# First tile of a streaming-encoder kernel: all of K before the halo's norm, constants requested later, the next tile's x staged a step ahead

## The chip, the cores and the metric

The kernel runs on the 8 cores of one Trainium2 chip; each core does half of one of four prompt streams (4,096 frames) and four of the 32 running streams, with no talk between the cores. The metric is the device time of the slowest core, in microseconds.

## The reference

One pre-norm layer of a hybrid encoder (D = 2048, 8 heads of 128, FFN width 5632). What each core computes:

```python
xn = rms_norm(x, norm_mix_g)
q, k, v, u, vb, ga, gb = split(xn @ w_in)                 # 9216 columns
a = band_attention(q, k, v)       # own 64-frame chunk and the 8 before it, bias by distance
s = gelu(u) * (causal(w_s) @ rms_norm(gelu(vb)) + b_s)    # 128-frame chunks, 8 groups
x = x + (sigmoid(ga) * (a @ w_a) + sigmoid(gb) * (s @ w_b)) @ w_out
h = causal_conv3(rms_norm(x) @ w_up)                      # 2 x 5632 columns
x = x + (gelu(h_gate) * h_val) @ w_down
y = rms_norm(x, norm_final_g)
```

Outputs are y for the prompt and the sample frames, the newest K and V rows, the gating values and the convolution's last rows.

## The kernel before

Activations lie transposed, features on partitions and frames along the row. A core walks over eight tiles of 512 frames (loop over `i` at the end of `build`). Tile 0 carries 66 columns more (64 sample frames and 2 frames of left context, tensor `xTe`), so that its rows are 578 wide and its matmuls are cut in two sets of 289 columns (`XS0`); the other tiles use one set of 512. Tile 0 also needs K and V of the 576 frames before the core's first one, the halo: `hst` is its x, `xnH` its normed x.

A tile goes: vb, u, the spatial gate, Q, K, V and attention, merge, out-projection, FFN; tile 0 does K and V first (`kv_first`). The FFN runs in two halves: up-projection of groups 0 to 5 and their down-projection, then groups 6 to 10 and theirs. A group is 4 columns of 128 features, each with a gate and a value part; the convolution runs behind on DVE and ACT (`ConvPipe`). A step of the up-projection is two feature columns with both parts, 64 matmuls of 512 columns, or in tile 0 128 of 289; a step of the down-projection is two output columns.

Weights come in blocks of up to 128 x 4096 (`wload`) through a ring of five buffers, seven in tile 0's FFN. In the first use a block is read in f32 from `wblk` by a casting DMA of the POOL queue; by the rule in `keeps` it is stored in bf16 to `wscr` in tile 0, 1 or 2, and from then on read from there by SP.

There is no scheduler that reorders: each engine executes its instructions in the order in which the code is written, and `Sched.finish` adds the waits (a read waits for the last writer of its keys, a write for the readers). So a wait holds up all that stands behind it on its engine, DMA issues included. `Region` lets buffers overlap: `wbd` and `xnH` lie in x's region RX, the bias table `TB` in RT under `xTe`, and the staging buffer `xst` in RA behind the FFN's slots (two slots in tile 0, where the rest holds the convolution's sample state; four later).

Around the change: the setup before the loop (from line 453) loads x, xe, the halo and the constants on SP, computes the norm of x (`Stats`, squares on ACT and DVE, column sums on PE, Ln and Exp on ACT, products on DVE), then of the halo, and prepares bias table, masks and gate weights through the six temporaries `tmpf`. `kv_first` does four K columns, the halo of these four, then column and halo in turn. `next_norm` reads the next tile's x twice: once in the second up-projection for the sum of squares (squares on ACT), once in the second down-projection for the product (DVE). It issues the loads where they are used, on the ACT queue for `i` below 3 and on POOL from there.

Of the kernel before, what the change touches and what calls it, by code (L numbers as in the profile page):

```python
# [13 lines left out]
NH = 8  # L14
HALO = 576
# [192 lines left out]
def build(n_main=8, do_ext=True):  # L208
    nc = bass.Bass("TRN2", target_bir_lowering=False)
    S = Sched(nc)  # L210
# [23 lines left out]
    mk_d = din("mk", [128, 640])  # L234
# [92 lines left out]
    VR = sb("VR_sb", [128, 8, 1024], BF16)  # L327
    NTMP = 6
# [128 lines left out]
    for k in range(16):  # L457
        S.dma("sp", hst[:, k, :], xT_d[k * 128:(k + 1) * 128, 0:HALO], reads=(), writes=RA.keys(("hst", k)), sem=("hst", k))
# [69 lines left out]
    sth = Stats([(0, 288), (288, 288)])  # L528
    for k in range(16):
        for q in range(2):  # L530
            sth.chunk(q, hst[:, k, 288 * q:288 * q + 288], RA.keys(("hst", k)), "act")
    sth.end()
    for k in range(16):
        S.op("dve", lambda e, k=k: e.scalar_tensor_tensor(xnH[:, k, :], hst[:, k, :], gcols[:, k:k + 1], rinv[:, 0:HALO],
                                                          ALU.mult, ALU.mult),
             reads=RA.keys(("hst", k)) + ["gcols"] + RI, writes=RX.keys(("xnH", k)))
# [10 lines left out]
    S.dma("sp", tb_s, TB[:].rearrange("p h m -> p (h m)"), reads=TBALL, writes=["tb_s"], sem="tbst")
    setup_load(tmpf[:, 0, 0:128], hones_d, [("tmpf", 0)])
    S.op("act", lambda e: e.copy(honesb[:], tmpf[:, 0, 0:128]), reads=[("tmpf", 0)], writes=["honesb"])
    setup_load(tmpf[:, 3, 0:128], triu_d, [("tmpf", 3)])  # L550
    for g in range(NH):
        t = 4 + (g % 2)
        S.dma("sp", tmpf[:, t, 0:128], wsT_d[g], reads=(), writes=[("tmpf", t)], sem=("tmpf", t))
        S.op("dve", lambda e, g=g, t=t: e.tensor_tensor(wsT[:, g, :], tmpf[:, t, 0:128], tmpf[:, 3, 0:128], ALU.mult),
             reads=[("tmpf", t), ("tmpf", 3)], writes=["wsT"])
# [3 lines left out]
    S.op("pool", lambda e: e.memset(wbd[:], 0.0), writes=KWBD)
    for s_ in range(4):  # L560
        S.dma("sp", wbd[16 * s_:16 * s_ + 16, :, 16 * s_:16 * s_ + 16], wsT[0:16, :, 0:16], reads=["wsT"] + KWBD,
              writes=[("wbdl", s_)], sem="wbdl", total=True)
    setup_load(TBn[0:64, :], tbn_d, KTBN)
    setup_load(tmpf[0:64, 0, 0:512], mkn_d, [("tmpf", 0)])
    S.op("dve", lambda e: e.tensor_tensor(TBn[0:64, :], TBn[0:64, :], tmpf[0:64, 0, 0:512], ALU.add),
         reads=KTBN + [("tmpf", 0)], writes=KTBN)
# [358 lines left out]

    def kv_first(sets, state, chunk, wq):

        for c0 in (0, 2):
            for c in (c0, c0 + 1):
                run_all(chunk("k", c))  # L930
            if c0 == 2:
                for c in range(4):
                    run_all(k_halo(wq[("k", c // 2)], c))
        for c in range(4, 8):
            run_all(chunk("k", c))
            run_all(k_halo(wq[("k", c // 2)], c))
        for hf in range(2):
            run_all(v_half(hf, 0, True, False))
# [250 lines left out]
    def ffn(sets, first, side):  # L1189
# [5 lines left out]
        for (ga0, ga1) in ((0, 6), (6, 11)):  # L1195
            for ga in range(ga0, ga1):
                for c2 in range(0, 4, 2):
# [25 lines left out]
                    if ga0 == 6:  # L1223
                        side("up")
# [53 lines left out]
    def next_norm(i, nst, queue):  # L1278

        col = HALO + 512 * i  # L1280
        cnt = {"n": 0}

        def load(k):
            s_ = cnt["n"] % nst
            cnt["n"] += 1
            S.dma(queue, xst[:, s_, :], xT_d[k * 128:(k + 1) * 128, col:col + 512], reads=(), writes=RA.keys(("xst", s_)),
                  sem=("xst", queue, s_))
            return s_

        def up():  # L1290
            stt = Stats([(0, 512)])
            for k in range(16):
                s_ = load(k)
                stt.chunk(0, xst[:, s_, :], RA.keys(("xst", s_)), "act")
                if k % 2 == 1:
                    yield "up"
            yield "up"
            while True:
                r = yield "wait"
                if r == "mid":  # L1300
                    break
            stt.end()

        gen = up()
        next_k = {"k": 0}
        state = {"done": False}

        def side(what):
            if what == "up":
                if not state["done"] and next(gen) == "wait":  # L1310
                    state["done"] = True
            elif what == "mid":
                while not state["done"]:
                    if next(gen) == "wait":
                        state["done"] = True
                try:
                    gen.send("mid")
                except StopIteration:
                    pass
            else:  # L1320
                for _ in range(3):
                    k = next_k["k"]
                    if k >= 16:
                        return
                    next_k["k"] += 1
                    s_ = load(k)
                    S.op("dve", lambda e, k=k, s_=s_: e.scalar_tensor_tensor(
                        xn[:, k, 0:512], xst[:, s_, :], gcols[:, k:k + 1], rinv[:, 0:512], ALU.mult, ALU.mult),
                        reads=RA.keys(("xst", s_)) + ["gcols", RI[0]], writes=[("xn", k)])
        return side  # L1330

    wl = None
    for i in range(n_main):
        first = i == 0
        sets = XS0 if first else XS
        if first:
            state = {"have": set(), "v1": True}
            chunk, wq = qk_maker(sets, 0, False, state)
            kv_first(sets, state, chunk, wq)
# [19 lines left out]
        side = next_norm(i + 1, 2 if first else 4, "act" if i < 3 else "pool") if i + 1 < n_main else (lambda what: None)  # L1359
# [111 lines left out]
```

How the kernel before makes its waits and increments, by code:

```python
        def run(e, eng):  # L160
            es = eng_sem[e]
            for op in self.ops[e]:
                for sem, val in op.waits:
                    eng.wait_ge(sem, val)
                ins = op.fn(eng)
                if op.signal:
                    ins.then_inc(es, 1)
                if op.dma_key is not None:
                    ins.then_inc(dma_sem[op.dma_key], 16)
            if e == "sp":
                for sem, val in final_waits:
                    eng.wait_ge(sem, val)
```

## Time and profile before

| | us |
|---|---|
| median of 3 runs (7954.83 to 8901.42) | 7957.94 |
| the profiled execution, device time | 7940.01 |
| its span (core 1, slowest; the cores lie from 7902.6 to 7938.5) | 7938.5 |
| PE busy | 7257.4 (91%) |
| DVE busy | 3158.9 (40%) |
| ACT busy | 2076.9 (26%) |
| POOL busy | 294.7 (4%) |

The highest of the three runs was disturbed and is not used. The profile's times are from the first instruction of core 1. PE, DVE, ACT, POOL are the matmul, vector, scalar and general engines; SP only issues DMAs. A queue (SPq, ACTq, POOLq) is the issue of a DMA on that engine; q0 is the software queue that POOL feeds, q1 and q10 the hardware queues of SP and ACT. "Idle before" names what an engine waited for last. The granted clock is TensorE's, 1.00 for 2.4 GHz and 0.50 for 1.2 GHz.

### The profile page before, as it was taken

The page shows a single profiled execution, that of the slowest core. Times are in us where ns is not written, and L with a number is a line of the kernel's source. Part 1 is how long each engine was busy: PE and PEld are TensorE (multiplying, and loading weights), DVE is VectorE, ACT ScalarE, POOL GpSimd, SP SyncE. Part 2 cuts the span into 40 slices and gives each one's busy share as a digit, 9 for nine tenths or more (in the row PEclk, how much of TensorE's full clock was granted, in tenths as well). Part 3 has the DMA queues.
Part 4 walks back from the last instruction along what each step waited for, and adds up shares of the span by engine and source line. Part 5 has one row for each costly group of instructions (what it writes and reads, how often), then busy time and mean ns, then how long its engine had stood idle before and what let it go on. Part 6 is the DMA issues. An engine that isn't in the chain of part 4 may idle for free.

```text
span 7938.5 us, 105151 instructions; the slowest of 8 cores (7902.6 to 7938.5 us)
## 1 busy us (share of the span) xinstructions
PE 7257.4 (91%) x36913; PEld 3557.9 (45%) x36913; DVE 3158.9 (40%) x5486; ACT 2076.9 (26%) x4614; POOL 294.7 (4%) x496
## 2 busy tenths in 40 slices
PE   5869987889978899889999899999999899999998
PEld 3447765434433444334444444444444444444443
DVE  2222835323442234432445226532445226432445
ACT  1321412222231222312223313322223313322222
POOL 0000000000000000000000000000000000000000
PEclk8979998999988999999999999999999999999999
DMA  7578985558967478663445344553445344453443
GB/s 182 120 147 166 168 159 113 182 131 196 195 166 200 118 199 205 180 201 117 165 154 192 132 164 146 168 191 117 160 160 192 123 160 145 170 200 130 153 155 133
DMA packets 260531, 1281.09 MB, mean 161 GB/s; under 512 B 32688, under 2 KB 38448, under 8 KB 158512
## 3 DMA queue, kind: packets, MB, share of 16 engines
q1 hardware_dynamic: 186304, 964.99, 35.7%
q0 software_dynamic: 54960, 276.59, 20.2%
q10 hardware_dynamic: 18752, 32.78, 1.4%
q8 instruction: 307, 5.03, 0.3%
q14 instruction: 208, 1.70, 0.1%
HBM read 1351.36 MB, written 165.86 MB: 191 GB/s over the span
## 4 chain that ended last, share of the span: by engine, by line
PE 75%; DMA 13%; DVE 6%; issue 3%; ACT 2%; SPq 1%; DVEq 0%; ACTq 0%; POOL 0%; POOLq 0%
PE ps L388 75%; DMA xst_sb<-xT 5%; DMA wbuf_sb<-wblk 3%; DMA wbuf_sb<-wscr 3%; DVE tmpf_sb L1128 2%; SPq L93 1%; DVE xT_sb L1261 1%; DVE tmpf_sb L1214 1%; DMA tmpf_sb<-mk 1%; ACT tmpf_sb L818 0%; DVE tmpf_sb L674 0%; DMA VC_sb<-cv 0%; DVE tas_sb L1155 0%; DMA wscr<-wbuf_sb 0%; ACT tmpf_sb L1122 0%
## 5 line engine op out<-in xcount | busy, mean ns | idle before, releaser
L388 PE MATMUL ps<-xn_sb,wbuf_sb 128*128 128x512 bf16 (+1 forms) x19968 | 4139.1, 365 | 110.0 <-DMA wbuf_sb<-wscr 72.6
L388 PEld LDWEIGHTS ps<-xn_sb,wbuf_sb 128*128 128x128 bf16 x19968 | 1952.0, 98 | 2145.3 <-issue 185.0
L388 PE MATMUL ps<-act_sb,wbuf_sb 128*128 128x512 bf16 (+2 forms) x10552 | 2190.7, 364 | 119.4 <-DMA wbuf_sb<-wblk 88.7
L388 PEld LDWEIGHTS ps<-act_sb,wbuf_sb 128*128 128x128 bf16 x10552 | 1026.9, 98 | 1220.6 <-issue 162.5
L1128 DVE SCALAR_TENSOR_TENSOR tmpf_sb<-tmpf_sb,convp_sb 128x512 f32<-128x512 f32 x1408 | 1051.9, 748 | 315.1 <-ACT tmpf_sb L1120 163.0
L1214 DVE TENSOR_TENSOR tmpf_sb<-ps,rinv_sb 128x512 f32<-128x512 f32 (+2 forms) x792 | 499.9, 631 | 566.1 <-PE ps L388 556.2
L1088 DVE TENSOR_TENSOR tmpf_sb<-ps,tmpf_sb 128x512 f32<-128x512 f32 (+1 forms) x288 | 181.4, 639 | 1147.1 <-PE ps L388 1116.3
L1122 ACT ACTIVATE tmpf_sb<-tmpf_sb,convp_sb 128x512 f32<-128x512 f32 x704 | 571.4, 812 | 0.7
L1120 ACT COPY tmpf_sb<-hist_sb 128x2 f32<-128x2 f32 x704 | 134.4, 191 | 1565.0 <-DVE tmpf_sb L1214 1564.8
L388 PE MATMUL ps<-wbuf_sb,xn_sb 128*128 128x512 bf16 (+1 forms) x2112 | 489.7, 389 | 38.8 <-DVE tmpf_sb L674 34.3
L1247 DVE TENSOR_TENSOR xT_sb<-ps,xT_sb 128x512 f32<-128x512 f32 (+2 forms) x288 | 180.7, 631 | 833.8 <-PE ps L388 830.4
L842 DVE SCALAR_TENSOR_TENSOR tmpf_sb<-ps,TB_sb 128x128 f32<-128x128 f32 (+3 forms) x512 | 249.0, 491 | 588.6 <-PE ps L388 505.2
L1083 ACT ACTIVATE tmpf_sb<-ps 128x512 f32<-128x512 f32 (+1 forms) x288 | 154.4, 556 | 1208.6 <-PE ps L388 1208.6
L845 ACT ACTIVATE pbf_sb<-tmpf_sb 128x128 bf16<-128x128 f32 (+3 forms) x512 | 239.2, 469 | 433.2 <-DVE tmpf_sb L842 378.4
L388 PE MATMUL ps<-pbf_sb,onesD_sb 128*128 128x512 bf16 (+2 forms) x464 | 151.6, 376 | 214.4 <-ACT pbf_sb L486 74.9
L388 PEld LDWEIGHTS ps<-wbuf_sb,xn_sb 128*128 128x128 bf16 (+1 forms) x2112 | 209.7, 100 | 289.2 <-issue 63.6
L1183 DVE TENSOR_TENSOR act_sb<-tmpf_sb 128x512 bf16<-128x512 f32 x352 | 243.5, 692 | 34.0 <-DVE tmpf_sb L1128 2.3
L1132 ACT ACTIVATE tmpf_sb<-tmpf_sb 128x512 f32<-128x512 f32 x352 | 222.2, 631 | 108.0 <-DVE tmpf_sb L1128 106.8
L388 PE MATMUL ps<-pbf_sb,VR_sb 128*128 128x128 bf16 (+3 forms) x512 | 159.6, 312 | 84.8 <-ACT tmpf_sb L819 50.1
L486 ACT ACTIVATE pbf_sb<-xT_sb 128x512 bf16<-128x512 f32 x136 | 85.3, 630 | 548.6 <-DVE xT_sb L1247 410.5
L93 POOL DMA_DIRECT2D wbuf_sb<-wblk x246 | 130.5, 532 | 2460.9 <-PE ps L388 2301.3
L1109 DVE TENSOR_TENSOR xT_sb<-ps,xT_sb 128x512 f32<-128x512 f32 (+2 forms) x144 | 91.1, 632 | 282.4 <-PE ps L388 280.7
(131 smaller groups left out, 2701.3 us busy)
## 6 DMA issues: line engine op xcount, KB each, us to landing
wbuf_sb<-wscr SPq DMA_DIRECT2D x549, 1024.0 KB, 5.5
wbuf_sb<-wblk POOLq DMA_DIRECT2D x143, 1024.0 KB, 13.5
wscr<-wbuf_sb SPq DMA_DIRECT2D x84, 1024.0 KB, 9.1
wbuf_sb<-wscr SPq DMA_DIRECT2D x94, 768.0 KB, 4.7
wbuf_sb<-wscr SPq DMA_DIRECT2D x94, 640.0 KB, 4.6
wbuf_sb<-wscr SPq DMA_DIRECT2D x84, 512.0 KB, 5.5
xT_sb<-xT SPq DMA_DIRECT2D x144, 256.0 KB, 8.7
y<-xT_sb SPq DMA_DIRECT2D x128, 256.0 KB, 4.4
```

What stands on the lines that cost most here:

```text
L93: op = self._add(eng, lambda e, out=out, in_=in_: e.dma_start(out=out, in_=in_), reads, writes)
L388: S.op("pe", lambda e: e.matmul(out, lhsT, rhs, start=start, stop=stop, skip_group_check=skip), reads=reads, writes=pk(b))
L842: S.op("dve", lambda e: e.scalar_tensor_tensor(tmpf[:, t, 0:nq], ps[sbk][:, 0:nq], 60.0, TB[:, h, m0:m0 + nq], ALU.min, ALU.add), reads=pk ...
L845: S.op("act", lambda e: e.activation(pbf[:, p, 0:nq], tmpf[:, t, 0:nq], AF.Exp), reads=[("tmpf", t)], writes=[("pb", p)])
L1083: S.op("act", lambda e, b=b, t=t, n=n: e.activation(tmpf[:, t, 0:n], ps[b][:, 0:n], AF.Sigmoid), reads=pk(b), writes=[("tmpf", t)])
L1088: S.op("dve", lambda e, b=b, t=t, n=n: e.tensor_tensor(tmpf[:, t, 0:n], ps[b][:, 0:n], tmpf[:, t, 0:n], ALU.mult), reads=pk(b) + [("tmpf", ...
L1122: S.op("act", lambda e: e.activation(tmpf[:, ta, 0:512], tmpf[:, th, 2:514], AF.Identity, bias=convp[:, c, 3:4], scale=convp[:, c, 2:3]), ...
L1128: S.op("dve", lambda e, tap=tap: e.scalar_tensor_tensor(tmpf[:, ta, 0:512], tmpf[:, th, tap:tap + 512], convp[:, c, tap:tap + 1], tmpf[:, ...
L1132: S.op("act", lambda e: e.activation(tmpf[:, ta, 0:512], tmpf[:, ta, 0:512], AF.Gelu), reads=[("tmpf", ta)], writes=[("tmpf", ta)])
L1183: S.op("dve", lambda e: e.tensor_tensor(act[:, slot, 0:512], tmpf[:, t0, 0:512], tmpf[:, ta, 0:512], ALU.mult), reads=[("tmpf", t0), ("tmp ...
L1214: S.op("dve", lambda e, th=th, b=b, a=a, m=m, off=off: e.tensor_tensor(tmpf[:, th, 2 + a:2 + a + m], ps[b][:, off:off + m], rinv[:, a:a + ...
L1247: S.op("dve", lambda e, ap=ap, b=b, off=off, m=m: e.tensor_tensor(ap, ps[b][:, off:off + m], ap, ALU.add), reads=pk(b) + ky, writes=ky)
```

## The change

1. In the setup the halo's loads and the whole preparation of constants go; only x, xe, gcols, BS and convp are loaded there. Four K weight blocks are requested at once before `kv_first`; the halo's 16 loads are put behind the second of them (`reads=[("wb", 1)]`), the constants' loads behind all four. The constants no longer pass through `tmpf` but lie side by side in `stage` and `mkn4`, which use the bytes of V's slots 3 to 7.
2. `kv_first` does all eight K columns of the 578 own columns, then the halo's norm (squares on ACT and DVE in turn), then the eight halo columns; the constants' arithmetic stands behind the second halo column.
3. `next_norm` keeps two counters. A new call at the end of the first step of group 6 ("start") issues as many loads as there are buffers; each later step uses two, and then issues two more. In the down-projection a step uses three (two in tile 0) and refills. All loads are on the ACT queue, in every tile.

```diff
@@ setup @@
-    for k in range(16):
-        S.dma("sp", hst[:, k, :], xT_d[...], reads=(), writes=RA.keys(("hst", k)), sem=("hst", k))
...
-    setup_load(TB[:], tbg_d.rearrange("h r m -> r h m"), TBALL)
-    setup_load(tmpf[:, 1, 0:512], mk_d[:, 0:512], [("tmpf", 1)])
...
+    def halo_load():
+        for k in range(16):
+            S.dma("sp", hst[:, k, :], xT_d[k * 128:(k + 1) * 128, 0:HALO], reads=[("wb", 1)], ...)
+    def constants_load():
+        setup_load(TB[:], tbg_d.rearrange("h r m -> r h m"), TBALL)
+        setup_load(stage[:, 0:640], mk_d, KST + [("sg", 0)])
...
+    def constants():
+        for h in range(NH):
+            S.op("dve", lambda e, h=h: e.tensor_tensor(TB[:, h, :], TB[:, h, :], stage[:, 0:640], ALU.add), ...)
...
@@ kv_first @@
-        for c0 in (0, 2):
-            for c in (c0, c0 + 1):
-                run_all(chunk("k", c))
-            if c0 == 2:
-                for c in range(4):
-                    run_all(k_halo(wq[("k", c // 2)], c))
-        for c in range(4, 8):
+        for c in range(8):
             run_all(chunk("k", c))
+        halo_norm()
+        for c in range(8):
             run_all(k_halo(wq[("k", c // 2)], c))
+            if c == 1:
+                constants()
@@ ffn @@
-                        side("up")
+                        side("start" if ga == 6 and c2 == 0 else "up")
@@ next_norm @@
+        def ahead():
+            while pos["load"] < 32 and pos["load"] < pos["use"] + nst:
+                n = pos["load"]
+                pos["load"] += 1
+                k, s_ = n % 16, n % nst
+                S.dma("act", xst[:, s_, :], xT_d[...], reads=(), writes=RA.keys(("xst", s_)), sem=("xst", s_))
...
+            if what == "start":
+                ahead()
+            elif what == "up" or what == "mid":
+                for _ in range(min(2 if what == "up" else 16, 16 - pos["use"])):
+                    k, s_ = use()
+                    stt.chunk(0, xst[:, s_, :], RA.keys(("xst", s_)), "act")
...
+                ahead()
...
@@ the loop over tiles @@
+            for pr in range(4):
+                wq[("k", pr)] = qk_load("k", pr)
+                if pr == 1:
+                    halo_load()
+            constants_load()
             kv_first(sets, state, chunk, wq)
...
-        side = next_norm(i + 1, 2 if first else 4, "act" if i < 3 else "pool") ...
+        side = next_norm(i + 1, 2 if first else 4) ...
```

On POOL, at the start of the program, the difference between before and now (wbuf is the ring of weight buffers):

```order
-L464 MEMSET onesb_sb 128x128
-L559 MEMSET wbd_sb 128x512
-L93 DMA wbuf_sb<-wblk 128x4096 x20
+L462 MEMSET onesD_sb 128x128
+L463 MEMSET cols_sb 128x1
+L464 MEMSET cols_sb 128x1
+L465 MEMSET onesb_sb 128x128
+L93 DMA wbuf_sb<-wblk 128x4096 x4
+L558 MEMSET wbd_sb 128x512
+L93 DMA wbuf_sb<-wblk 128x4096 x16
```

Four weight loads now stand ahead of the memset of wbd, sixteen behind it.

On SP, at the start, the difference (hst is the halo's x, the two wscr rows are stores of K weights):

```order
 L93 DMA gcols_sb<-gcols 128x56
-L93 DMA hst_sb<-xT 128x576 x16
 L93 DMA BS_sb<-bs 128x1024
 L93 DMA convp_sb<-convp 128x352
+L93 DMA hst_sb<-xT 128x576 x16
+L93 DMA wscr<-wbuf_sb 128x4096 x2
 L93 DMA TB_sb<-tbg 128x8x640
-L93 DMA tmpf_sb<-mk 128x512
-L93 DMA tmpf_sb<-mk 128x128
+L93 DMA stage_sb<-mk 128x640
```

The halo's loads and two weight stores now stand between convp and the bias table.

On ACT, at the end of a step of the second up-projection of tile 0, before (hx and tas are the convolution's sample columns, L486 is the square):

```order
L1158 ACTIVATE tas_sb<-tas_sb 128x64
L93 DMA xst_sb<-xT 128x512
L486 ACTIVATE pbf_sb<-xst_sb 128x512
L93 DMA xst_sb<-xT 128x512
L486 ACTIVATE pbf_sb<-xst_sb 128x512
L1145 COPY hx_sb<-hsh_sb 128x4x2
```

And now, at the end of the second step (the first one ends with the two loads of "start"):

```order
L1164 ACTIVATE tas_sb<-tas_sb 128x64
L487 ACTIVATE pbf_sb<-xst_sb 128x512 x2
L93 DMA xst_sb<-xT 128x512 x2
L1151 COPY hx_sb<-hsh_sb 128x4x2
L1152 COPY hsh_sb<-hx_sb 128x8
```

A square now follows loads that were issued 26 rows earlier, at the end of the step before.

## Rows read from the trace of the kernel before

**Rows 1.** PE's waits, whole span: us in total, times, longest us.

```profile
PE ps L388 <- ACT pbf_sb L486: 74.9, 35, 13.8
...
PE ps L388 <- ACT tmpf_sb L1120: 66.7, 9, 10.9
...
PE ps L388 <- ACT hx_sb L1145: 50.8, 6, 14.0
...
PE ps L388 <- ACT KT_sb L700: 35.5, 1, 35.5
```

**Rows 2.** Timeline of all engines, start: begin us, length us, what [idle before <-releaser].

```profile
1.06 9.15 SPq L93 DMA_DIRECT2D xT_sb<-xT  x16
...
10.26 0.67 SPq L93 DMA_DIRECT2D xTe_sb<-xe  x1
...
25.41 0.77 ACT L508 ACTIVATE rinv_sb<-rinv_sb 128x512 f32<-128x512 f32 x2
...
26.07 11.57 ACT L486 ACTIVATE pbf_sb<-hst_sb 128x288 bf16<-128x288 f32 x32
...
26.13 0.75 DVE L522 SCALAR_TENSOR_TENSOR xn_sb<-xT_sb,gcols_sb,rinv_sb 128x512 bf16<-128x512 f32 x1 [1.52 <-ACT rinv_sb L508]
...
40.70 0.53 POOL L559 MEMSET wbd_sb<- 128x512 bf16 x1 [39.05 <-DVE xn_sb L522]
...
41.22 2.85 POOL L93 DMA_DIRECT2D wbuf_sb<-wblk  x5
...
42.79 0.29 DVE L525 SCALAR_TENSOR_TENSOR xn_sb<-xTe_sb,gcols_sb,rinv_sb 128x66 bf16<-128x66 f32 x1
...
45.10 11.75 DVE L534 SCALAR_TENSOR_TENSOR xnH_sb<-hst_sb,gcols_sb,rinv_sb 128x576 bf16<-128x576 f32 x16 [2.02 <-ACT rinv_sb L508]
...
52.94 18.29 PE L388 MATMUL ps<-xn_sb,wbuf_sb 128*128 128x289 bf16 x128 [14.75 <-DMA wbuf_sb<-wblk]
```

**Rows 3.** The same timeline where K ends and V begins.

```profile
166.25 4.18 PE L388 MATMUL ps<-xn_sb,wbuf_sb 128*128 128x289 bf16 x32
...
170.27 4.08 PE L388 MATMUL ps<-xnH_sb,wbuf_sb 128*128 128x288 bf16 x32
...
174.19 17.43 PE L388 MATMUL ps<-wbuf_sb,xn_sb 128*128 128x512 bf16 x80
```

**Rows 4.** ACT's timeline, first staging step of tile 0.

```profile
1106.28 0.35 ACTq L93 DMA_DIRECT2D xst_sb<-xT  x1
...
1117.33 0.63 ACT L486 ACTIVATE pbf_sb<-xst_sb 128x512 bf16<-128x512 f32 x1 [10.82 <-DMA xst_sb<-xT]
...
1131.73 0.63 ACT L486 ACTIVATE pbf_sb<-xst_sb 128x512 bf16<-128x512 f32 x1 [13.77 <-DMA xst_sb<-xT]
```

**Rows 5.** PE's timeline, second half of tile 0's FFN.

```profile
1085.78 16.24 PE L388 MATMUL ps<-xn_sb,wx_sb 128*128 128x289 bf16 x128
...
1132.51 0.58 PE L388 MATMUL ps<-pbf_sb,onesD_sb 128*128 128x512 bf16 x1 [14.02 <-ACT hx_sb L1145]
...
1429.60 0.62 PE L388 MATMUL ps<-pbf_sb,onesD_sb 128*128 128x512 bf16 x3
```

**Rows 6.** Stage table, tiles 0 to 3: engines busy us (count); clock, DMA share, GB/s.

```profile
1086.00:1443.00 357.00, 270.35 (x1967) 199.45 (x1966) 171.79 (x467) 97.12 (x291) 15.85 (x30) 0.88 0.59 129
2180.00:2478.00 298.00, 232.21 (x992) 99.25 (x992) 117.30 (x172) 77.14 (x175) 12.68 (x24) 0.88 0.75 179
3177.00:3448.00 271.00, 224.98 (x991) 97.73 (x989) 118.07 (x173) 77.22 (x175) 6.34 (x12) 0.92 0.72 196
4128.00:4344.00 216.00, 214.87 (x996) 96.02 (x995) 120.35 (x173) 77.71 (x175) 15.05 (x28) 1.00 0.54 182
```

**Rows 7.** DMA queues from 42 to 84 us: packets, MB, share of 16 engines.

```profile
q0 software_dynamic: 719, 5.24, 77.2%
q1 hardware_dynamic: 794, 2.03, 20.6%
```

**Rows 8.** DMA issues from 0 to 130 us: count, KB each, us to landing.

```profile
xTe_sb<-xe SPq DMA_DIRECT2D x1, 528.0 KB, 10.4
```

More of the change, by code:

```diff
@@ L327, in build @@
     VR = sb("VR_sb", [128, 8, 1024], BF16)
+    vr0 = nc.sbuf_base - 16384
+    stage = nc.alloc_sbuf_tensor_at("stage_sb", [128, 2048], F32, offset=vr0 + 8192)
+    mkn4 = nc.alloc_sbuf_tensor_at("mkn4_sb", [128, 512], F32, offset=vr0 + 6144)
     NTMP = 6
@@ L527, in build @@
              reads=XE(k) + ["gcols", RI[1]], writes=[("xn", k)])
[L528 to L536, printed above, removed]
@@ L547, in build @@
[L547 to L555, printed above, removed]
@@ L556, in build @@
-    st["tmp"] = 0
     KWBD = RX.keys("wbd")
     KTBN = RX.keys("TBn")
[L559 to L566, printed above, removed]
+    KST = [("VR", s_, hf) for s_ in range(4, 8) for hf in range(2)]
@@ new lines, in halo_load @@
+    def halo_load():
+        for k in range(16):
+            S.dma("sp", hst[:, k, :], xT_d[k * 128:(k + 1) * 128, 0:HALO], reads=[("wb", 1)], writes=RA.keys(("hst", k)),
+                  sem=("hst", k))
+    def constants_load():
+        setup_load(TB[:], tbg_d.rearrange("h r m -> r h m"), TBALL)
+        setup_load(stage[:, 0:640], mk_d, KST + [("sg", 0)])
+        setup_load(stage[:, 640:768], hones_d, [("sg", 1)])
+        setup_load(stage[:, 768:896], triu_d, [("sg", 2)])
+        for g in range(NH):
+            S.dma("sp", stage[:, 896 + 128 * g:1024 + 128 * g], wsT_d[g], reads=(), writes=[("sg", 3, g)], sem=("sgw", g))
+        setup_load(TBn[0:64, :], tbn_d, KTBN)
+        setup_load(mkn4[0:64, :], mkn_d, [("VR", 3, 0), ("VR", 3, 1), ("sg", 5)])
@@ new lines, in constants @@
+    def constants():
+        for h in range(NH):
+            S.op("dve", lambda e, h=h: e.tensor_tensor(TB[:, h, :], TB[:, h, :], stage[:, 0:640], ALU.add),
+                 reads=TBK[h] + [("sg", 0)], writes=TBK[h])
+        S.dma("sp", tb_s, TB[:].rearrange("p h m -> p (h m)"), reads=TBALL, writes=["tb_s"], sem="tbst")
+        S.op("act", lambda e: e.copy(honesb[:], stage[:, 640:768]), reads=[("sg", 1)] + KST, writes=["honesb"])
+        for g in range(NH):
+            S.op("dve", lambda e, g=g: e.tensor_tensor(wsT[:, g, :], stage[:, 896 + 128 * g:1024 + 128 * g], stage[:, 768:896], ALU.mult),
+                 reads=[("sg", 2), ("sg", 3, g)], writes=["wsT"])
+        S.op("pool", lambda e: e.memset(wbd[:], 0.0), writes=KWBD)
+        for s_ in range(4):
+            S.dma("sp", wbd[16 * s_:16 * s_ + 16, :, 16 * s_:16 * s_ + 16], wsT[0:16, :, 0:16], reads=["wsT"] + KWBD,
+                  writes=[("wbdl", s_)], sem="wbdl", total=True)
+        S.op("dve", lambda e: e.tensor_tensor(TBn[0:64, :], TBn[0:64, :], mkn4[0:64, :], ALU.add),
+             reads=KTBN + [("sg", 5), ("VR", 3, 0), ("VR", 3, 1)] + KST, writes=KTBN)
@@ L1276, in x_resid, with next_norm @@
                   sem=("x", k))
-    def next_norm(i, nst, queue):
+    def next_norm(i, nst):
         col = HALO + 512 * i
[L1281 to L1306, printed above, removed]
-        def side(what):
[L1309 to L1319, printed above, removed]
-            else:
[L1321 to L1326, printed above, removed]
@@ new lines, in next_norm, with use @@
+        pos = {"load": 0, "use": 0}
+        stt = Stats([(0, 512)])
+        def ahead():
[3 more added lines that the diff above has]
+                k, s_ = n % 16, n % nst
+                S.dma("act", xst[:, s_, :], xT_d[k * 128:(k + 1) * 128, col:col + 512], reads=(), writes=RA.keys(("xst", s_)),
+                      sem=("xst", s_))
+        def use():
+            n = pos["use"]
+            pos["use"] += 1
+            return n % 16, n % nst
@@ new lines, in side @@
+        def side(what):
+            if what == "start":
[4 more added lines that the diff above has]
+                    stt.chunk(0, xst[:, s_, :], RA.keys(("xst", s_)), "act")
+                    if what == "mid":
+                        ahead()
+                ahead()
+                if what == "mid":
+                    stt.end()
+            else:
+                for _ in range(min(2 if nst == 2 else 3, 32 - pos["use"])):
+                    k, s_ = use()
@@ L1329, in side @@
                         reads=RA.keys(("xst", s_)) + ["gcols", RI[0]], writes=[("xn", k)])
+                if what == "down":
+                    ahead()
         return side
@@ L1358, in build @@
         out_proj(sets, first)
-        side = next_norm(i + 1, 2 if first else 4, "act" if i < 3 else "pool") if i + 1 < n_main else (lambda what: None)
+        side = next_norm(i + 1, 2 if first else 4) if i + 1 < n_main else (lambda what: None)
         stt = ffn(sets, first, side)
```

17 lines of the change are left out of this document (10 added, 7 removed).

## The prediction

> **What bounds the kernel now.** I read the table of PE's waits first. PE is busy 91% of the span, so only its gaps can be won. In [rows 1] the reader is to see that three large entries name ACT as the one that came last (74.9, 66.7 and 50.8 us), and that one single wait of 35.5 stands beside them; the entries above them, waits for weights, are not touched by this change. The timelines then tell where these are.
>
> The start [rows 2, 3]: x is read and its norm ready at 26.2 us, but the weight loads are issued only at 41.2 us, because POOL's memset of wbd stands ahead of them and its bytes lie in x's buffer. PE's first K matmul comes at 52.94, four columns are through at 71.2, and then PE stands: ACT's and DVE's copies of K wait behind the constants, whose last loads leave SP one by one. V begins at 174.19.
>
> The second place is the second half of the FFN (up-projection of groups 6 to 10, then its down-projection), where the next tile's x is staged. In [rows 4] ACT issues a load, waits 10.82 us for it, squares it, issues the next and waits 13.77 us; the convolution's copies are behind that, and PE stands 14.0 us [rows 5]. The stage table [rows 6] prices it: tile 3, whose loads go over POOL, needs 216 us at a granted clock of 1.00; tiles 1 and 2, over ACT, 298 and 271 at 0.88 and 0.92 (a mean of the two levels, 1.2 and 2.4 GHz). Tile 0 has half-wide matmuls and takes 357.
>
> **The change, part one: the start.** POOL now issues four K weight loads at once and the memset after them, so they run beside x. How the DMA engines share this is the first unknown. The nearest row is the stretch of 42 to 84 us, where five weight loads ran beside the bias table's load from SP [rows 7]: 719 packets of the software queue and 794 of the hardware queue in 42 us, so neither held the other off. 640 of the 719 are the five loads (128 rows each). Four loads, 512 packets, then take 512/640 x 42 = 33.6 us, and let 512/640 x 794 = 635 packets of SP through. x and xe are 16 x 128 + 128 = 2,176 packets; alone they took from 1.1 us to xe's landing at 10.3 + 10.4 = 20.7 [rows 2, 8], 9.0 ns each. The 1,541 left take 13.9 us. So xe lands at 1.5 + 33.6 + 13.9 = 49 and the norm is ready 5.5 us later as before (20.7 to 26.2), at 54.5.
>
> The Trainium skill ("DMA: Bandwidth & Descriptors", Queues, rings and completion order) speaks against this part: each DMA engine goes round between the queues that have work, a packet at a time, so the early weights must delay x. The trace agrees, with its 719 to 794. If each queue ran as if alone, the norm would still be ready at 26.2.
>
> From the norm, in order: DVE writes xn in 43.1 - 26.1 = 17.0 us [rows 2], and PE's first column follows it (+0.5). Seven more columns of 32 matmuls take 170.27 - 166.25 = 4.02 us each [rows 3], 28.1. The halo's squares come after the last K copy (0.5); they took 11.57 on ACT alone [rows 2], with PE's 32 sums beside them, so I leave 11 for two engines with the same three buffers. Ln and Exp are the 2.0 for which DVE waited before xnH. xnH takes 11.75 on DVE with PE one step behind (+0.4), then seven halo columns, 7 x 4.02 = 28.1. Sum: 17.5 + 28.1 + 0.5 + 11 + 2.0 + 12.2 + 28.1 = 99.4, so V begins at 154 instead of 174.19: **20 us gained**.
>
> What hides the rest: the halo's 4.7 MB wait for the second weight load and then for x on SP's own queue; they have from 49 to the squares at 100, and before, issued behind x and xe, they were loaded and squared by 37.6 [rows 2]. On SP two stores of K weights, then the bias table and the constants follow; the table waits for xe's last reader (71 us) and is needed after the second halo column (130). Its DVE work, eight adds of 640 columns, eight products and one add, is an estimated 8 x 0.94 + 8 x 0.29 + 0.75 = 10.6 us (from the 0.75 of 512 columns and the 0.29 of 66 [rows 2]) in front of the third column's copy; PE has eight banks, two to a column, some 16 us of cover. Without cover it costs 10.6. Bounds: x not held back, 28 us earlier, 48 gained; x only after all four loads, 1.5 + 33.6 + 19.6 + 5.5 = 60, and the constants uncovered, 4 gained.
>
> **Part two: the staging.** Now two loads (four in tiles 1 to 6) are issued a step before they are squared, and refilled after each step's use. What is at stake: tile 1, 298 - 216 = 82; tile 2, 271 - 216 = 55. Tile 0 without waits is 1,920 matmuls at 16.24/128 = 0.127 us [rows 5], 244, and some 48 sums at 0.62/3 = 0.21 [rows 5], so 254: at stake 103. In all 240 us.
>
> What comes back. Tile 1: its DMA engines were busy 0.75 x 298 = 223 us [rows 6], more than 216; they will not run without gaps, and at 0.93, which I choose a little under the 77.2 + 20.6 = 97.8% of [rows 7], where both queues always had work, they need 240: 24 back. Tile 2: 0.72 x 271 = 195, or 210 at 0.93: room, but three loads a step go through four buffers in the down-projection: 8 back. Tile 0: 0.59 x 357 = 211, room in 254; but with two buffers a pair must land within a step of 128 matmuls, 16.2 us, less squares and issue. One after the other the two loads took 10.82 + 13.77 = 24.6 [rows 4]; each paid its own start, and together I take 17: one or two us back in each of eight steps, and the same at the end: 16. So 87 + 58 + 47 = **192 us gained**. Bounds: 24.6 for a pair would give back 8 x 8.4 = 67 in tile 0, and no gain in tile 1 and half in tile 2 leaves 36 + 0 + 27 = 63; nothing given back but tile 1's 8 leaves 232.
>
> In tiles 3 to 6 the loads move from POOL to ACT: 4 x 32 issues at 0.35 us [rows 4], 45 us of ACT (tile 6 stages the last). ACT is busy 77.71 of 216 us there, PE 214.87 [rows 6]. I count zero; without cover 45.
>
> **Sum.** The profiled execution took 7940.0 us (span 7938.5 and 1.5 around it). 7940 - 20 - 192 = 7728. The median shown is 7957.9, 18 above it, so the time to expect is **7746 us**. A measurement of this kernel can tell about 2%, 159 us, from no change; 212 is beyond that.
>
> **Rivals.** (a) *x is not held back*: weights and x run side by side without loss. For it: in [rows 7] the weights alone fill 77% of the engines and leave some room. Against it: the other 21% went to a load far smaller than x. 28 more: 7718. (b) *The transfers become the wait*: the staged x still arrives late, or the weights do, in tiles 0 and 1. For it: tile 1's 223 busy us out of 216, and 24.6 for two loads in tile 0. Then 63 instead of 192: 7957.9 - 20 - 63 = 7875, within 2%. That is also the case in which the change does not do what it says, since with two buffers each refill waits for the squares of its own step. (c) *Slower*: the loads of tiles 3 to 6 sit on ACT in front of the convolution. If a refill's wait and landing exceed the look-ahead of two steps (2 x 64 full-wide matmuls, some 28 us), ACT stands there as in tile 2, four times 55, while tiles 0 to 2 keep their waits: 7958 - 20 + 220 = 8158. Against it: the DMA share of tile 3 is 0.54 [rows 6], lowest of the four, and the longest landing of [rows 4] is half of 28. (d) *The start gains nothing* (4) and the staging as forecast: 7762; it lies inside the forecast's own range.
>
> **Chances and range.** Forecast (with d) 0.64, a 0.16, b 0.15, c 0.05. The forecast's own range is 7700 to 7800. To leave no more than 2 in 10 out I reach from 7685 (a, with little given back) to 7830, part of the way to b. Faster by over 2% means below 7799: nearly all of the forecast and a, 0.78; within 2%, b and the rest, 0.17; slower 0.05.
>
> **What would show it.** Right: the first K matmul near 55 us, not 27; 256 matmuls of the main K in which PE waits for no copy of ACT; V near 154; in the table of waits the entries of hx_sb and of line 1120's copy gone; the stages of tiles 0 to 2 at 270, 240 and 224 us, clock near 1.00, with DMA share above 0.9 in tile 1; tiles 3 to 6 unchanged. Wrong: PE still waiting for ACT's squares in tile 0 while ACT waits for xst_sb, weights as the new releaser in tile 1 for more than 40 us, or stages of tiles 3 to 6 longer than 216.

## The result

The changed kernel takes 0.9749 of the time before (95% interval 0.9707 to 0.9791): about 7758 us where 7957.9 stood, faster by 2.5%. A second comparison, among the experiments below, gave 0.9751 (0.9683 to 0.982). The forecast was 7746. The profiled execution took 7753.6 us, its slowest core 7752.1. Executions in which a die showed a lower granted clock than elsewhere are left out of the ratios, and such a die out of the means below.

The ratios here are known to between 0.2% and 1.2%, and much below is smaller than that. So I use two finer measures. *Die mean*: the mean span of the four cores of a die, over all timed executions of a kernel (a die counts where its four cores' mean is within 0.8% of that kernel's lowest). Its scatter between dies is 9 to 21 us, so a mean over twelve would be good to about 4; but where a kernel was timed in two sets, these lie 3, 3, 11 and 17 us apart, so a difference of 10 between die means is not certain. *Stage*: the second half of a tile's FFN, from its first up-projection matmul to the first matmul of the next tile's v/b part, read from PE's timeline of all eight cores and averaged.

| mean of eight cores, us | before | after | after, second profile |
|---|---|---|---|
| V begins | 173.0 | 157.1 | 157.8 |
| tile 0's stage begins | 1081.4 | 1066.1 | 1070.4 |
| stage of tile 0 / 1 / 2 | 361.0 / 303.0 / 267.5 | 264.2 / 246.9 / 223.6 | 271.9 / 250.5 / 223.8 |
| stage of each of tiles 3 to 6 | 215.4 | 222.5 | 222.6 |
| end of tile 2's stage to end of tile 6's | 3563.4 | 3589.5 | 3589.8 |
| last matmul | 7903.0 | 7706.8 | 7727.5 |

The two profiles of one and the same kernel differ by 20 us at the end and by 8 in tile 0's stage. Only the stages of tiles 3 to 6 repeat to a few tenths.

**PE's waits in the kernel after**, slowest core (us in total, times, longest):

```profile
PE ps L391 <- DMA wbuf_sb<-wblk: 100.0, 30, 16.7
PE ps L391 <- DMA wbuf_sb<-wscr: 83.7, 38, 19.2
PE ps L391 <- ACT pbf_sb L487: 53.0, 37, 12.1
PE ps L391 <- ACT tmpf_sb L816: 51.4, 54, 2.3
PE ps L391 <- DVE tmpf_sb L671: 35.9, 11, 5.8
...
PE ps L391 <- ACT rinv_sb L506: 34.8, 7, 6.3
PE ps L391 <- DVE pbf_sb L489: 34.5, 23, 7.3
```

Against [rows 1], the entries of hx_sb, of the convolution's first copy (now line 1126) and of KT_sb are gone, and the squares on ACT (line 487) fell from 74.9 to 53.0, while those on DVE (line 489) rose from 21.4 to 34.5. One entry is all but new: seven waits for rinv_sb at line 506, the Ln of a norm, 34.8 us. The table of before has one such wait, 5.9 us:

```profile
PE ps L388 <- DVE pbf_sb L488: 21.4, 19, 5.4
...
PE ps L388 <- ACT rinv_sb L505: 5.9, 1, 5.9
```

**The start after**, PE's timeline (begin us, length us, what [idle before <-releaser]):

```profile
55.76 0.64 PE L391 MATMUL ps<-xn_sb,wbuf_sb 128*128 128x289 bf16 x2 [2.32 <-DVE xn_sb L526]
...
71.55 31.07 PE L391 MATMUL ps<-xn_sb,wbuf_sb 128*128 128x289 bf16 x226 [0.41 <-DVE xn_sb L526]
104.10 0.28 PE L391 MATMUL ps<-pbf_sb,onesD_sb 128*128 128x288 bf16 x1 [1.48 <-ACT tmpf_sb L697]
...
119.08 39.45 PE L391 MATMUL ps<-xnH_sb,wbuf_sb 128*128 128x288 bf16 x256 [2.79 <-DVE xnH_sb L930]
158.59 16.78 PE L391 MATMUL ps<-wbuf_sb,xn_sb 128*128 128x512 bf16 x76
```

The first K matmul stands at 55.76 (forecast 55); the last 226 main matmuls run in one piece, where [rows 2, 3] had gaps; V begins at 158.59 (forecast 154, before 174.19).

**The stages after** (tiles 0 to 3; from:to us, length, PE, PEld, DVE, ACT and POOL busy us (count), granted clock, DMA share, GB/s):

```profile
1073.00:1335.00 262.00, 251.72 (x1954) 193.04 (x1969) 171.54 (x467) 96.95 (x291) 15.86 (x30) 0.99 0.85 176
2063.00:2316.00 253.00, 221.72 (x972) 96.68 (x989) 118.34 (x172) 77.42 (x175) 12.68 (x24) 0.95 0.95 211
3013.00:3236.00 223.00, 214.96 (x975) 95.95 (x992) 121.02 (x173) 77.68 (x175) 6.34 (x12) 0.99 0.87 234
3920.00:4142.00 222.00, 215.09 (x972) 96.08 (x990) 120.14 (x173) 77.67 (x175) 0.00 (x0) 0.98 0.55 180
```

These answer to [rows 6]: 262, 253 and 223 against the forecast's 270, 240 and 224, with the clock back from 0.88 to 0.95 or more, and tile 1's DMA share at 0.95. But tile 3 grew from 216 to 222.

### The profile page after: what moved, and what is told of

Its sections match the earlier page's. It is cut to its first block, busy times and chain, and to the rows that moved or that the text cites. A ratio compares the mean times of both kernels' runs of the same rounds, so it can differ in the third digit from the quotient of the medians.

```text
span 7752.1 us, 104505 instructions; the slowest of 8 cores (7705.6 to 7752.1 us)
## 1 busy us (share of the span) xinstructions
PE 7207.1 (93%) x36305; PEld 3547.0 (46%) x36913; DVE 3167.5 (41%) x5494; ACT 2072.7 (27%) x4598; POOL 225.6 (3%) x368
## 4 chain that ended last, share of the span: by engine, by line
PE 80%; DMA 9%; DVE 4%; issue 3%; ACT 2%; SPq 2%; DVEq 0%; another core or an unknown queue 0%; ACTq 0%; POOL 0%; POOLq 0%
PE ps L391 80%; DMA wbuf_sb<-wscr 3%; DMA wbuf_sb<-wblk 3%; DMA xst_sb<-xT 2%; SPq L93 2%; DVE xT_sb L1267 1%; DVE tmpf_sb L1134 1%; DMA VC_sb<-cv 1%; ACT tmpf_sb L815 0%; DVE tmpf_sb L671 0%; DVE tmpf_sb L1220 0%; DMA wscr<-wbuf_sb 0%; ACT tmpf_sb L816 0%; ACT pbf_sb L842 0%; DVE tmpf_sb L839 0%
## 5 line engine op out<-in xcount | busy, mean ns | idle before, releaser
L391 PE MATMUL ps<-xn_sb,wbuf_sb 128*128 128x512 bf16 (+1 forms) x19633 | 4095.0, 363 | 102.2 <-DMA wbuf_sb<-wscr 55.7
L391 PE MATMUL ps<-pbf_sb,VR_sb 128*128 128x256 bf16 (+1 forms) x511 | 159.3, 312 | 89.0 <-ACT tmpf_sb L816 51.4
L391 PE MATMUL ps<-pbf_sb,onesD_sb 128*128 128x512 bf16 (+3 forms) x430 | 134.7, 366 | 86.9 <-ACT pbf_sb L487 48.8
L1115 DVE TENSOR_TENSOR xT_sb<-ps,xT_sb 128x512 f32<-128x512 f32 (+2 forms) x144 | 91.1, 632 | 280.2 <-PE ps L391 270.3
L1119 ACT ACTIVATE xn_sb<-xT_sb,gcols_sb 128x512 bf16<-128x512 f32 x128 | 92.4, 722 | 398.8 <-DVE xT_sb L1115 392.3
```

The lines of the kernel that those rows point to most:

```text
L391: S.op("pe", lambda e: e.matmul(out, lhsT, rhs, start=start, stop=stop, skip_group_check=skip), reads=reads, writes=pk(b))
```

## Why tiles 3 to 6 became longer

The forecast put nothing there. In the profile of after, 19 us of the waits for Ln stand in these four tiles, 4.75 in each, at the same place. Tile 2, all engines, where the up-projection ends:

```profile
3154.45 0.59 PE L391 MATMUL ps<-pbf_sb,onesD_sb 128*128 128x512 bf16 x2
...
3157.67 1.28 ACT L506 ACT_TABLE_LOAD   x1
...
3158.97 0.69 ACT L506 ACTIVATE rinv_sb<-ps,cols_sb 128x512 f32<-128x512 f32 x1
...
3159.80 6.42 PE L391 MATMUL ps<-act_sb,wbuf_sb 128*128 128x512 bf16 x23 [4.75 <-ACT rinv_sb L506]
```

And tile 3 of the kernel before:

```profile
4269.56 0.59 PE L388 MATMUL ps<-pbf_sb,onesD_sb 128*128 128x512 bf16 x2
...
4269.99 5.34 PE L388 MATMUL ps<-act_sb,wbuf_sb 128*128 128x512 bf16 x24
...
4272.78 1.28 ACT L505 ACT_TABLE_LOAD   x1
...
4274.08 0.69 ACT L505 ACTIVATE rinv_sb<-ps,cols_sb 128x512 f32<-128x512 f32 x1
```

Ln begins 4.52 us after the last two sums in both (3158.97 - 3154.45 and 4274.08 - 4269.56). Before, PE went straight on to the down-projection; after, it waits until Ln has been through. Yet the down-projection does not read rinv. What they can share is a PSUM bank, and the trace leaves buffer numbers out. PE's order of instructions, built from each kernel with its numbers, has them. Tile 1, before:

```order
L388 MATMUL ps0<-xn_sb,wbuf_sb 128x512 x16
L388 MATMUL ps7<-pbf_sb,onesD_sb 128x512 x2
L388 MATMUL ps2<-act_sb_56,wbuf_sb 128x512 x10
```

and after:

```order
L391 MATMUL ps7<-xn_sb,wbuf_sb 128x512 x16
L391 MATMUL ps1<-pbf_sb,onesD_sb 128x512 x2
L391 MATMUL ps1<-act_sb_56,wbuf_sb 128x512 x10
```

Before, the sums were in bank 7 and the down-projection began in bank 2. After, both are in bank 1. The new `next_norm` makes its `Stats` object at once, ahead of the whole FFN; the old one made it inside a generator, at the end of the first step of the second half. `Stats` takes a bank from the rotation and keeps it; the other seven go round. After 48 groups and 16 banks of the first half and 40 groups of the second, 104 = 14 x 7 + 6, the rotation is two banks short of the sums' when `end()` releases that: the final norm takes the one between, and the down-projection takes the sums'. Made at the end of the first step of the second half, 36 = 5 x 7 + 1 groups follow, and other banks come up.

That is an argument; the next two kernels test it.

## The experiments

**1. The bank taken later.**

```diff
-        stt = Stats([(0, 512)])
+        hold = {}
...
             if what == "start":
+                hold["s"] = Stats([(0, 512)])
                 ahead()
...
```

> Edit to the kernel after: the next tile's sum of squares takes its PSUM bank at the first step of the second FFN half, as the kernel before did, and not ahead of the whole FFN; nothing else moves. Theory 'bank': PE's seven waits for ACT's Ln (34.8 us in the kernel after, 5.9 in the kernel before) are there because the rotation of banks hands the first down-projection group the very bank that the Ln still reads; taken 64 groups later it hands another. Expected: tiles 1 to 6 lose their wait of 4.75 each, tile 0 keeps about 6, span 7752 - 28.5 = 7724, ratio to before 0.971. Rival 'late sums': the sums end too late because their last squares come in the last step, then the bank makes no difference: waits stay at about 35 us, span 7752, ratio 0.975.

Measured: ratio 0.9736 (0.971 to 0.9762), die mean 7726 (9 dies) against 7741 for the kernel after (12 dies). One wait for Ln is left, 7.4 us on the slowest core, in tile 0, where a group takes two banks: there the order has the down-projection begin in banks 5, 6, 7 and 0, and 0 is the sums'. Tiles 3 to 6 have stages of 215.4 again, as before. So "late sums" falls. But only 15 of 28.5 us reach the end. From the end of tile 2's stage to that of tile 6's, the eight cores' mean fell from 3589.7 to 3570.4 where four stages of 7.2 less would give 3561. Two waits in the next tiles' parts before the FFN are longer (these four tiles together, eight cores): that for the spatial gate's bank, which DVE empties at line 671, 23.0 us against 18.5, and that for weights from the scratch copy, 41.7 against 29.2. The kernel before has 5.6 to 5.7 us a tile in the first of them, experiment 2 has 2.5 to 2.9; it changes with the order in which banks come up. Together the two grew by 17, not by the missing 9, and the kernel before and experiment 3, which do the same work here, differ by 11 in this stretch (3563.4 and 3552.5). So where the 9 went is not shown.

**2. The bank held longer.**

```diff
                 if what == "mid":
                     stt.end()
+                    resv.add(stt.b[0])
             else:
+                resv.discard(stt.b[0])
                 for _ in range(min(2 if nst == 2 else 3, 32 - pos["use"])):
```

> Edit to the kernel after: the PSUM bank of the next tile's sum of squares stays reserved until the first down-projection group of the second half has taken its banks. Theory 'bank': all seven waits for Ln go, tile 0's too, span 7752 - 34.8 = 7717, ratio to before 0.970; what may follow late is the first addition of the down-projection on DVE. Rival 'late sums': waits stay at about 35 us, span 7752.

Measured: ratio 0.9703 (0.9684 to 0.9722), die mean 7701 (14 dies, two sets). No wait for Ln anywhere. PE's waits on the slowest core:

```profile
PE ps L391 <- DMA wbuf_sb<-wscr: 100.9, 16, 19.8
PE ps L391 <- DMA wbuf_sb<-wblk: 98.6, 30, 15.9
PE ps L391 <- ACT pbf_sb L487: 52.5, 37, 10.9
...
PE ps L391 <- DVE tmpf_sb L671: 28.4, 11, 5.8
```

40 us off the die mean of the kernel after, a little more than the 34.8 of the table. Two rows tell why a wait of 4.75 can cost 7.2 (222.6 - 215.4). PE alone around the wait in tile 3 of the kernel after, and around the same place here:

```profile
4061.00:4066.00 5.00, 0.29 (x2) 0.76 0.49 134
4066.00:4076.00 10.00, 9.96 (x37) 0.78 0.20 62
4076.00:4090.00 14.00, 13.89 (x65) 1.00 0.70 218
```

```profile
4069.00:4083.00 14.00, 14.00 (x67) 1.00 0.53 153
```

The columns are length, PE busy us (matmuls), granted clock, DMA share, GB/s. In the 10 us behind the wait the clock is 0.78, a mix of the two levels, 1.2 and 2.4 GHz, and 37 matmuls run where 48 would at the rate of 67 in 14 us. That is 10 us x 11/48 = 2.3, and 4.75 + 2.3 = 7.1. Cut where the level changes, the same stretch reads:

```profile
4066.00:4070.40 4.40, 4.36 (x11) 0.50 0.00 0
4070.40:4076.00 5.60, 5.60 (x28) 1.00 0.36 111
```

So a gap of 4.75 us on a busy PE brought its clock down to the lower level, and it stayed there for 4.4 us behind the gap. Over the eight cores and tiles 3 to 6 of this profile that time is 2.9 to 5.9 us, and the stages go with it, from 221.8 to 223.2 us: about half of that time is lost.

The same kernel again, beside experiment 8:

> The same kernel as bank_late, beside the next on one chip: ratio to before 0.970, eight-core mean span near 7695, stages of the second FFN halves of tiles 0 to 6 at 260, 251, 216 and four times 215.4.

Die means of both sets together are the 7701 above; the second set's stages are 258.6, 253.6, 216.3 and four times 215.4.

**3. The start's part alone.** The kernel before with the first tile's part, and the old `next_norm`.

> Edit to the kernel before: only the first tile's part of the change (K of 578 columns first, the halo's norm behind it, halo and constants requested later); the next tile's x is staged as in the kernel before. By the forecast's start term 20 us are gained, span 7938.5 - 20 = 7918; by the trace of the kernel after, whose second FFN half of tile 0 begins 12.7 us earlier, 7926, ratio 0.998. Rival 'start gains nothing': 7938. The stages of tiles 0, 1 and 2 stay at 357, 298 and 272 us and tiles 3 to 6 show no wait for Ln, if the two parts of the change are independent.

Measured: ratio 0.998 (0.995 to 1.0009), die mean 7918 (6 dies) against 7934.5 before (49 dies): 16 us. V begins at 157.8 instead of 173.0 (eight cores), tile 0's stage at 1072.7 instead of 1081.4; stages 363.0, 303.2, 267.0 and 215.4. The start's part does what it was meant to, and no wait for Ln comes with it.

**4. The staging alone.** The kernel before with the new `next_norm`, and the old start.

> Edit to the kernel before: only the staging of the next tile's x (loads a step ahead on ACT's queue, sums at the steps, the bank taken ahead of the FFN); the first tile's start as in the kernel before. By the forecast's staging term 192 us are gained, 7938.5 - 192 = 7746, ratio 0.976; by the trace of the kernel after, where the stages of tiles 0, 1 and 2 gave 95.6, 44.5 and 48.7 and tiles 3 to 6 took 24.5 back, 7774, ratio 0.979. Rival 'the start is what counts': 7940 minus little.

Measured: ratio 0.9803 (0.9703 to 0.9902), die mean 7771 (8 dies): 163 us gained. Stages 270.3, 252.1, 223.3 and 222.5; waits for Ln 40.8 us a core (37.3 and 40.7 in the two profiles of the kernel after). 16 + 163 = 179 beside the whole change's 193, with errors of some 8: the two parts add as far as this can tell.

**5. The kernel after once more**, as a measure of the scatter.

> The kernel after, unchanged, as the measure for the three kernels timed with it on the same chip: core spans of 7706 to 7752 (mean of the eight 7728), ratio 0.975, waits for Ln about 35 us. If the eight cores' boundaries of tiles 0 to 2 lie 10 us or more elsewhere than in the first profile of this kernel, differences of that size between runs say nothing.

Measured: ratio 0.9751 (0.9683 to 0.982), last matmul 20 us later than in the first profile. Differences of 10 us between single profiles say nothing, save in the stages of tiles 3 to 6.

**6. The queue.** Experiment 2 with the loads of tiles 3 to 6 issued from POOL again.

```diff
-                S.dma("act", xst[:, s_, :], ...)
+                S.dma(queue, xst[:, s_, :], ...)
...
-        side = next_norm(i + 1, 2 if first else 4) ...
+        side = next_norm(i + 1, 2 if first else 4, "act" if i < 3 else "pool") ...
```

> The kernel after with the bank reserved later, and the loads of tiles 3 to 6 issued from POOL again as in the kernel before. Theory 'the queue costs nothing' (the forecast's term of 0): periods of tiles 3 to 6 stay at 888 to 893 us as with the bank alone. Rival 'ACT pays for the issue': the second halves' down-projections of tiles 3 to 6, 73.3 to 74.5 us in the kernel after against 71.8 before, come back to 71.8, 8 us in all.

Measured: ratio 0.9716 (0.9592 to 0.9841); stages of tiles 3 to 6 at 215.4, to the tenth as with ACT's queue; end of tile 2's stage to end of tile 6's 3560.8 against 3553.9 and 3560.0. The queue costs nothing that shows. The rival's 2 us per down-projection are gone with the wait, on ACT's queue as on POOL's; they fit the 2.3 of the clock, above. (The die mean, 7716 from 6 dies, is 14 higher, but in the profile its cores were 12 us late when tile 0's stage began, where the two kernels are the same, and their last tile, the same too, took 14 longer.)

**7. The weights held back.** K's second to fourth weight block is requested only when 12 of x's 16 pieces have landed.

```diff
-                wq[("k", pr)] = qk_load("k", pr)
+                wq[("k", pr)] = qk_load("k", pr, X(11) if pr else ())
...
-            S.dma("pool", flat, wblk_d[bi, :, 0:n], reads=(), writes=wkeys, ...)
+            S.dma("pool", flat, wblk_d[bi, :, 0:n], reads=after, writes=wkeys, ...)
```

> Edit to the kernel after: the loads of K's second to fourth weight block are requested only when piece 12 of x's 16 has landed, the first block at once as before. Theory 'sharing' (the forecast's start term: early weights and x share the DMA engines): the last of x lands about 6 us earlier than 48, the first K matmul stands near 49 instead of 55.8, V begins near 152 instead of 158.6, span about 7746. Rival 'not held back': x lands at the same time, V begins at 158.6, span 7752. Second rival: the blocks come too late for K's third column and V begins at 160 or later.

Measured, PE's timeline (columns as above):

```profile
51.26 30.52 PE L391 MATMUL ps<-xn_sb,wbuf_sb 128*128 128x289 bf16 x226 [0.41 <-DVE xn_sb L526]
83.26 0.28 PE L391 MATMUL ps<-pbf_sb,onesD_sb 128*128 128x288 bf16 x1 [1.48 <-ACT tmpf_sb L697]
...
98.34 40.79 PE L391 MATMUL ps<-xnH_sb,wbuf_sb 128*128 128x288 bf16 x256 [2.79 <-DVE xnH_sb L930]
139.18 17.21 PE L391 MATMUL ps<-wbuf_sb,xn_sb 128*128 128x512 bf16 x78
```

Every row is 20 us earlier than in the kernel after, three times what was expected. DMA issues, 0 to 50 us, of the kernel after (count, KB each, median us from issue to landing):

```profile
xT_sb<-xT SPq DMA_DIRECT2D x16, 256.0 KB, 28.4
wbuf_sb<-wblk POOLq DMA_DIRECT2D x4, 1024.0 KB, 24.3
```

and here, with the row of POOL's timeline where the second to fourth weight load go out (begin us, length us):

```profile
wbuf_sb<-wblk POOLq DMA_DIRECT2D x5, 1024.0 KB, 15.1
xT_sb<-xT SPq DMA_DIRECT2D x16, 256.0 KB, 13.7
...
24.41 1.59 POOL L93 DMA_DIRECT2D wbuf_sb<-wblk  x3 [21.71 <-DMA xT_sb<-xT]
```

So the early weights did hold x back: in the median a piece of x took 28.4 us beside four weight loads and 13.7 with one up to 24.4 us. The forecast's own sum, with one load in place of four, gives this size: 128/640 x 42 = 8.4 us, 159 packets of SP let through and 2,017 left at 9.0 ns, so xe lands at 1.5 + 8.4 + 18.2 = 28 instead of 49, an estimate of 21 us. The expectation of 6 or 7 was mis-sized, not the sharing. What the rule weighed in the prediction says (the Trainium skill, "DMA: Bandwidth & Descriptors", Queues, rings and completion order: an engine with two queues to serve takes them in turn, packet by packet) agrees with that.

But the ratio came out at 0.9783 (0.9754 to 0.9812). So it was run again:

> The same kernel as weights_late, because its first result (V 20 us earlier, yet the mean of undisturbed dies 15 us above the kernel after) and the pair with the bank reserved later (14 us below) have opposite signs. If the early start is worth what it is in the pair, the die mean comes out near 7727; if the first result was right, near 7756; near 7741 the start is worth nothing by the end.

0.9729 (0.9649 to 0.981). Together the die mean is 7743 (16 dies), against 7741 for the kernel after (the two sets 7756 and 7739): 20 us ahead at V, nothing at the end. Profile by profile the lead goes step by step. In means of two profiles each, eight cores, it is 18 us at V, 13 where tile 0's stage begins, 12 at its end, 5 at the end of tile 1's stage and 1 at the end of tile 2's; the two profiles of the kernel after differ at these points by 1, 4, 12, 16 and 17.

**8. Both edits**, 2 and 7.

> The kernel after with both edits: the sums' bank reserved until the first down-projection group has its banks, and K's second to fourth weight block requested once piece 12 of x has landed. If the gains add: V begins at 139 (19 earlier), tile 0's second FFN half ends some 10 us earlier, no wait for Ln, ratio 0.970 - 0.001 to 0.002. Rival 'the transfers of tiles 0 and 1 are the wait': the 19 us of the start are gone by the end of tile 1's stage, ratio as the bank alone, 0.970.

Measured: ratio 0.968 (0.9606 to 0.9755).

> The same kernel as bank_late_weights_late. 'The start's 19 us last to the end': V begins at 138.5 and the ratio is 0.0025 below that of bank_late on the same chip. Rival 'the weight transfers of tiles 0 and 1 take them back': V at 138.5, but the end of tile 1's stage less than 8 us ahead of bank_late's, same ratio within the interval.

V begins at 138.5 and 138.3 us (158.3 and 157.6 with the bank alone), and tile 1's stage ends 16 and 9 us earlier, so the lead is not gone there, as the rival had it. Die mean over both sets 7687 (14 dies) against 7701 with the bank alone: 14 us, and 7689 against 7703 on the one chip that timed both. By the scatter between dies the error is 4, by that between sets more. This is the fastest kernel of the study, 54 us (0.7%) below the kernel after by die means. Whether the 20 us of the start really last here in part and not in experiment 7 is left open; taken together the later weights are worth some 6 us, a third of what they give at V.

**9. Tile 1 with fewer loads.** Experiment 2 with 28 of 32 loads of x left out in tile 1 (the norm there reads the first four again, so tile 2's numbers are others).

```diff
                 k, s_ = n % 16, n % nst
+                if i == 2 and n >= nst:
+                    continue
```

> bank_late, with 28 of the 32 loads of the next tile's x left out in tile 1 alone (7.3 MB less to move; the sums and the norm there read again what the first 4 loads brought, so tile 2's numbers are others). Theory 'transfers': tile 1's stage (251 us, DMA share 1.00 in its first part and 211 GB/s in all) waits for the DMA engines; with 7.3 MB less it falls by up to 7.3 MB / 211 GB/s = 35 us, to its neighbours' 216. Rival 'order of work on ACT and DVE': the squares and the norm stand in PE's way, stage stays at 245 to 251.

Tile 1's stage on core 5, experiment 2 first (columns: length, PE busy, clock, DMA share, GB/s):

```profile
2083.00:2334.00 251.00, 223.01 (x993) 0.95 0.95 210
```

```profile
2080.00:2306.00 226.00, 217.95 (x993) 0.98 0.93 202
```

25 us less, of 35 at most; the mean of eight cores is 225.8 against 251.0 and 253.6. So tile 1 waits for its transfers: removing PE's wait for Ln there gained nothing (251.0 and 253.6 against 246.9 and 250.5), removing loads did. Whether it is their bytes or the time in which a single load lands was not separated. The timeline of DVE in tile 1 of the kernel after shows how the wait reaches PE:

```profile
2276.80 0.75 DVE L1318 SCALAR_TENSOR_TENSOR xn_sb<-xst_sb,gcols_sb,rinv_sb 128x512 bf16<-128x512 f32 x1 [5.63 <-DMA xst_sb<-xT]
...
2285.59 0.75 DVE L1318 SCALAR_TENSOR_TENSOR xn_sb<-xst_sb,gcols_sb,rinv_sb 128x512 bf16<-128x512 f32 x1 [8.04 <-DMA xst_sb<-xT]
...
2290.91 0.75 DVE L1318 SCALAR_TENSOR_TENSOR xn_sb<-xst_sb,gcols_sb,rinv_sb 128x512 bf16<-128x512 f32 x1 [4.57 <-DMA xst_sb<-xT]
...
2291.57 1.28 DVE L1253 TENSOR_TENSOR xT_sb<-ps,xT_sb 128x512 f32<-128x512 f32 x2
...
2292.41 1.23 ACT L487 ACTIVATE pbf_sb<-xT_sb 128x512 bf16<-128x512 f32 x2 [20.46 <-DVE xT_sb L1253]
```

DVE's additions of the down-projection (line 1253) queue behind three steps of the next norm, each of which waits for a load; ACT's squares wait for the additions, and PE for the squares, 12.06 us, the longest under line 487 in the table of waits:

```profile
2293.18 1.18 PE L391 MATMUL ps<-pbf_sb,onesD_sb 128*128 128x512 bf16 x2 [12.06 <-ACT pbf_sb L487]
```

## Why the prediction was right, and where a step failed

**The forecast as a whole.** 7746 against 7758, inside its own range, and faster by over 2% as given the most weight. The staging held within 1 us and the start within 5; one term counted at zero was wrong by 29. That the total came within 12 is partly luck: the error at zero should have put it further off, and the profiles of one kernel lie 20 us apart. By die means the gain is 193 us where the forecast had 212.

**"The start: 20 us gained".** 15.5 by the eight cores at V, 13 where tile 0's stage begins (9 in experiment 3), 16 by die means in experiment 3. The mechanism was right: the share of the DMA engines put the first K matmul at 55.76 against 55. The 4 us are small steps of its list, read on core 0: K's main part ended at 102.6 instead of 100.1 (PE paced by DVE in the first column, then 226 matmuls in 31.07), and the halo's squares to xnH took 15.0 (104.10 to 119.08) instead of 13 and a half. "The constants under cover" held: the halo columns run as one row of 256 matmuls.

**Rival a, "x is not held back".** It was, by experiment 7. Holding most of the weights back instead gave 20 of the rival's 28 us at V; at the end of the program little of it is left.

**"Staging: 87 + 58 + 47".** 93 + 54 + 44 (means of two profiles): 191 against 192. That tile 1 is bound by its transfers was right (experiment 9), at a DMA share of 0.95 against the 0.93 chosen; its stage is 249 and not 240 because its engines were busy 0.95 x 253 = 240 us and not the 223 taken from [rows 6]. They moved no more for it: 211 GB/s x 253 us = 53.4 MB, and before 179 x 298 = 53.3. So busy time in one schedule was not a fixed amount of work to carry into another; why the same bytes took longer was not tested. The sizes of the other two hide errors that cancelled. Their stages, 268 and 224, are the forecast's 270 and 224, but with the wait for Ln in them; without it (experiment 2) they are 259 and 216, against floors of 254 and 216. "16 back" and "8 back" should have been 5 and nothing.

**"In tiles 3 to 6 ... I count zero".** This is the step that failed, and the forecast's own sign of it came, stages longer than 216. Its reason was sound as far as it went, the queue costs nothing (experiment 6), and so rival c fell. But I looked only at the instructions that the diff moves. It also moves the moment at which `Stats` takes its bank, and with that which bank every later group gets. Where the forecast had nothing, the runs showed a wait for Ln of 4.75 us in each of these tiles, on a PSUM bank that the sums and the down-projection share, and a lower clock behind it: 7.2 us a tile, 29 in four, of which 26 show between the ends of tiles 2 and 6 (a stretch that is known to some 10). With these 26 the sum would have been 7772 instead of 7746, 14 above what was measured rather than 12 below. The shared bank could be read beforehand from PE's order with its bank numbers.

**Rival b, "the transfers become the wait".** True of tile 1 alone.

What the trace shows here speaks for a rule of the Trainium skill ("Perfetto Trace Analysis", Optimizing Tensor Performance, Matmuls), that independent groups should go round the banks so that one is emptied while the next is computed. The runs add that a rotation by counting, with one bank held across a phase, kept to it before only because of where the count stood.

## What to carry to other kernels

When an edit moves the point at which a buffer is taken from a rotation, look up which buffer each later user gets, not only which instructions moved: here it paid to release a bank held across a phase only after the next group had its own. Before you price a wait on an engine, look whether the stage waits for its transfers: tile 1, at a DMA share of 0.95, gave nothing for the wait removed and 25 us for the loads removed. Where profiles of one kernel differ by 20 us, look for effects in the stretches that repeat to a tenth.

## What was not expected of the hardware

A gap of 4.75 us on PE cost 7.2, since the granted clock was at its lower level for 2.9 to 5.9 us behind it. The same 53 MB kept the DMA engines busy for 223 us in one schedule and 240 in another. And 20 us won at the start of an eight-core program came to nothing at its end in one kernel and to 14 us, known poorly, in another; what takes them back was not found.
